# Eight small copies in the forget branch instead of one large copy ahead of all units

## The chip, the cores and the metric

The kernel runs on 8 cores of one Trainium2 chip. The work is split by queries: each core takes one tile of 128 of the 1024 time steps and computes its rows of the result from start to end, with no exchange between cores. The metric is the device time of the slowest core. Engines are named as in the profile: PE (TensorE matmul), PEld (TensorE weight load), DVE (VectorE), ACT (ScalarE), POOL (GpSimd), SP (SyncE, which issues transfers). ACT issues transfers too; what its sequencer does is listed as ACTq, and the transfers it issues run on queue q10, those of SP on queue q1. Both queues are served by the core's same 16 DMA engines.

## The reference

One encoder layer on x (1024 x 1024, float32):

```
h = RMSNorm(x);  proj = h @ w_in        # q, k, v of three branches, forget logits, gates
A: differential attention, 4 heads (two maps each), softmax(s + bias_a), o = (p0 - lam * p1) @ v, sub-norm
B: chunked band attention, 8 heads, own chunk + 8 before, softmax(s + bias_b[head]) @ v
C: forgetting attention, 8 heads, softmax(s + c_q - c_k) @ v,  c = cumsum(log_sigmoid(f))
x = x + (sum of gate_i * (o_i @ w_br_i)) @ w_out
x = x + SwiGLU(RMSNorm(x));  return RMSNorm(x)
```

The bias of A and of B depends only on the distance between key and query. For B it is `rel_table[clip(distance)]`, one table for each of the 8 heads; every row of the 128 queries needs the same vector of 767 values, read from a start that moves by one from row to row.

## The kernel before, in words

Every core holds its normalised and transposed input in SBUF, split into a high and a low float32r part, since each product is made of three passes (L1132, L1133, L1134). Weights stream through a ring of 8 slots of 512 KB: SP loads a slot (L484, tile w_raw), ACT rounds it to the high part (L584, w_hi), DVE (L877) or POOL (L544) subtracts for the low part (w_lo), and PE waits for that.

One list of steps, written by `make_steps`, is walked by every engine; each engine does its own part of each step in that order and waits on semaphores. The list begins with transposes of the input (ht), the value products of branch A (v), the forget logits (forget), the query product (q). Then come 12 units, each of one or two heads: units 0 to 3 are branch A, 4 to 7 are branch C (the forget branch), 8 to 11 are branch B (the band). In a unit, PE computes keys for the next unit (k), the scores (sc, L1276), transposes the softmax output (t, L1177) and multiplies by the values (pv, L1301 and L1302). The keys are stacked in SBUF by two transfers for each half (L522, L523, k_stack<-k_stack): the scores of a unit wait until all four of its shifts have landed (L1262). After the units come gates, branch products, the output product and the feed-forward part, which PE and the weight stream fill.

The biases of A and B reach SBUF by a detour. ACT and DVE make one vector for each head (t5_vec, rel_vec) early, and ACT stores them to DRAM (L691, L692, vec_a_dram and vec_b_dram). Since each of the 128 query rows reads its vector from another start, the vectors are copied 128-fold into DRAM (L700 to bias_a_dram, 4 heads of 1151 values; L701 to bias_b_dram, 8 heads of 767 values). These two copies are issued after the step v(A, 4). Later `load_bias(u)` fetches for unit u a skewed window of that copy into the tile bias (L644 for A, L647 for B; L650 fetches the cumulative sums for C). `load_bias(0)` stands after the step v(A, 7), and waits until the semaphore bias_stored is 32, so for both copies. The other calls stand at the end of the ACT part of each sc step. For A and B, POOL then adds the key mask (L556), and behind that in its order stand the low parts of weight slots.

ACT works strictly in order, and what its sequencer waits for holds everything behind it: in the step after v(A, 7) these are the high part of a weight slot (L584), and the evacuation of the forget logits (L709) that DVE (L946) needs before the PSUM bank is free for PE's next product (q of A, L1132). At the end of unit 7 the instructions behind `load_bias(8)` are the second half of the keys of unit 8 (L626, L627), the high part of the transposed probabilities (L615, tile probs_t_hi) which pv(7, 0) needs, and three weight slots.

## Time and profile before

| | |
|---|---|
| time, median of 3 runs | 604.94 us (604.13 to 635.52) |
| profiled execution, span of the slowest core (core 4) | 595.3 us |
| spans of the 8 cores | 588.7 to 595.3 us |
| PE busy | 517.7 us, 87% |
| DVE busy | 331.3 us, 56% |
| ACT busy | 300.3 us, 50% |
| POOL busy | 202.2 us, 34% |
| DMA | 110.90 MB, mean 186 GB/s |

The profile has the span of the profiled execution, and no time of its own for what lies around it; the median of the runs is 9.6 us above that span. PE is busy for 87% of the span, so the question for any change is where its remaining 78 us of idle time lie and what ends them. The chain of waits gives the share of the span by what the end depended on: the page names PE with 52%, DMA with 17%, and of that 7% for the one transfer bias_b_scratch<-vec_b_scratch.

### The profile page before, as it was taken

How to read it: one execution, taken by the hardware profiler on the slowest of the kernel's cores; microseconds unless marked ns; L12 is line 12 of the kernel's file. 1: busy time of each engine (PE TensorE's matmuls, PEld its weight loads, DVE VectorE, ACT ScalarE, POOL GpSimd, SP SyncE). 2: the span in 40 equal slices, each digit the busy share in tenths (PEclk: the TensorE clock that was granted, in tenths of full speed). 3: DMA queues.
4: the chain of work that ended last, by engine and by line, in shares of the span. 5: the costliest groups of instructions: out<-in, count | busy, mean ns of one | idle time of the engine just before them, and what ended most of it. 6: DMA issues, size and time to landing. Idle time of an engine off the chain costs nothing.

```text
span 595.3 us, 6768 instructions; the slowest of 8 cores (588.7 to 595.3 us)
## 1 busy us (share of the span) xinstructions
PE 517.7 (87%) x2497; PEld 418.6 (70%) x2497; DVE 331.3 (56%) x460; ACT 300.3 (50%) x459; POOL 202.2 (34%) x88
## 2 busy tenths in 40 slices
PE   1999942987988999999989999997796879999994
PEld 1768812866767888888888888886675666777773
DVE  2765501184555531154486124654677988888874
ACT  3554302543454431154456135565694658777783
POOL 0100103313314301111036026563776343565662
PEclk9999985998999999999999999999698989999998
DMA  8961999435434800364448019569695869999990
GB/s 221 258 229 22 127 159 245 148 97 144 128 88 138 248 1 0 141 178 139 107 109 266 1 54 323 164 203 271 190 330 182 275 220 311 323 348 347 332 349 36
DMA packets 34888, 110.90 MB, mean 186 GB/s; under 512 B 5164, under 2 KB 7596, under 8 KB 34088
## 3 DMA queue, kind: packets, MB, share of 16 engines
q1 hardware_dynamic: 32000, 95.39, 51.4%
q10 hardware_dynamic: 2856, 15.08, 11.1%
q8 instruction: 20, 0.33, 0.2%
q14 instruction: 12, 0.10, 0.1%
HBM read 98.85 MB, written 6.10 MB: 176 GB/s over the span
## 4 chain that ended last, share of the span: by engine, by line
PE 52%; DMA 17%; DVE 12%; ACT 8%; issue 4%; POOL 4%; ACTq 0%; SPq 0%; DVEq 0%; POOLq 0%
PE ps L1132 15%; PE ps L1134 14%; PE ps L1133 14%; DMA w_raw<-in_weights 8%; DMA bias_b_scratch<-vec_b_scratch 7%; POOL w_lo L544 4%; DVE w_lo L877 3%; ACT w_hi L584 3%; PE ps L1177 3%; PE ps L1276 2%; PE ps L1301 2%; PE ps L1302 1%; PE ps L1277 1%; ACT probs L745 1%; DMA x_all<-in_x 1%
## 5 line engine op out<-in xcount | busy, mean ns | idle before, releaser
L544 POOL TENSOR_TENSOR w_lo<-w_raw,w_hi 128x1024 fp32r<-128x1024 f32 x66 | 176.1, 2675 | 360.3 <-ACT w_hi L584 359.8
L584 ACT ACTIVATE w_hi<-w_raw 128x1024 fp32r<-128x1024 f32 x146 | 149.1, 1054 | 50.2 <-DMA w_raw<-in_weights 26.2
L877 DVE TENSOR_TENSOR w_lo<-w_raw,w_hi 128x1024 fp32r<-128x1024 f32 x80 | 143.5, 1818 | 39.7 <-ACT w_hi L584 39.3
L1132 PE MATMUL ps<-w_hi,h_hi 128*128 128x512 f32 x328 | 135.7, 414 | 29.5 <-DVE forget L946 19.1
L1133 PE MATMUL ps<-w_lo,h_hi 128*128 128x512 f32 x328 | 131.4, 401 | 0.0
L1134 PE MATMUL ps<-w_hi,h_lo 128*128 128x512 f32 x328 | 131.2, 400 | 0.0
L1132 PEld LDWEIGHTS ps<-w_hi,h_hi 128*128 128x128 f32 x328 | 63.9, 195 | 48.2 <-issue 35.2
L1134 PEld LDWEIGHTS ps<-w_hi,h_lo 128*128 128x128 f32 x328 | 63.7, 194 | 14.2
L1132 PE MATMUL ps<-h_hi,w_hi 128*128 128x512 f32 (+2 forms) x192 | 71.9, 375 | 0.6 <-DVE k_stack L985 0.6
L1133 PEld LDWEIGHTS ps<-w_lo,h_hi 128*128 128x128 f32 x328 | 64.0, 195 | 11.9
L1134 PE MATMUL ps<-h_hi,w_lo 128*128 128x512 f32 (+2 forms) x192 | 70.2, 366 | 0.0
L1133 PE MATMUL ps<-h_lo,w_hi 128*128 128x512 f32 (+2 forms) x192 | 70.2, 366 | 0.0
L941 DVE TENSOR_TENSOR v_split<-ps,v_split 128x512 fp32r<-128x512 f32 x21 | 14.5, 692 | 70.1 <-ACT v_split L696 70.1
L696 ACT ACTIVATE v_split<-ps 128x512 fp32r<-128x512 f32 x21 | 12.6, 598 | 79.2 <-PE ps L1134 79.2
L626 ACT ACTIVATE k_stack<-ps 64x512 fp32r<-64x512 f32 (+2 forms) x24 | 12.9, 539 | 57.6 <-PE ps L1277 26.2
L1132 PEld LDWEIGHTS ps<-h_hi,w_hi 128*128 128x128 f32 x192 | 36.6, 191 | 6.0 <-issue 1.0
L1134 PEld LDWEIGHTS ps<-h_hi,w_lo 128*128 128x128 f32 x192 | 36.5, 190 | 5.3
L1133 PEld LDWEIGHTS ps<-h_lo,w_hi 128*128 128x128 f32 x192 | 36.6, 191 | 4.8
L1002 DVE CUSTOM_DVE_ANT_0 probs<-ps,bias 128x1024 f32<-128x1024 f32 (+1 forms) x24 | 25.6, 1087 | 19.4 <-PE ps L1277 12.8
L1301 PE MATMUL ps<-v_split,probs_t_hi 128*128 128x128 f32 (+1 forms) x136 | 31.8, 276 | 4.5 <-DVE probs_t_lo L887 3.7
L556 POOL TENSOR_TENSOR bias<-bias,key_mask 128x640 f32<-128x640 f32 (+1 forms) x12 | 24.8, 2085 | 22.1 <-DMA bias<-bias_b_scratch 22.1
L1301 PEld LDWEIGHTS ps<-v_split,probs_t_hi 128*128 128x128 f32 x136 | 26.0, 191 | 8.6 <-DVE probs_t_lo L887 7.7
(172 smaller groups left out, 657.4 us busy)
## 6 DMA issues: line engine op xcount, KB each, us to landing
w_raw<-in_weights SPq DMA_DIRECT2D x146, 512.0 KB, 6.1
k_stack<-k_stack SPq DMA_DIRECT2D x32, 256.0 KB, 5.5
x_all<-in_x SPq DMA_DIRECT2D x8, 512.0 KB, 11.9
bias<-neg_c_scratch ACTq DMA_DIRECT2D x4, 1024.0 KB, 6.1
bias_b_scratch<-vec_b_scratch ACTq DMA_DIRECT2D x1, 3068.0 KB, 40.9
bias<-bias_b_scratch ACTq DMA_DIRECT2D x4, 640.0 KB, 6.5
bias_a_scratch<-vec_a_scratch ACTq DMA_DIRECT2D x1, 2302.0 KB, 22.6
bias<-bias_a_scratch ACTq DMA_DIRECT2D x4, 512.0 KB, 4.3
```

The lines of the kernel that those rows point to most:

```text
L544: nc.gpsimd.tensor_tensor(w_lo[:, r, :], w_raw[:, r, :], w_hi[:, r, :].bitcast(F32), ALU.subtract).then_inc(w_low[r], 1)
L556: last = nc.gpsimd.tensor_tensor(bias[:, m, 0:width], bias[:, m, 0:width], mask[:, T - width:T], ALU.add)
L584: nc.scalar.activation(w_hi[:, r, :], w_raw[:, r, :], ACT.Copy).then_inc(w_high[r], 1)
L626: nc.scalar.activation(k_st[0:HD, 0, cols], src[0:HD, 0:width], ACT.Copy)
L877: nc.vector.tensor_tensor(w_lo[:, r, :], w_raw[:, r, :], w_hi[:, r, :].bitcast(F32), ALU.subtract).then_inc(w_low[r], 1)
L941: nc.vector.tensor_tensor(v_view(b, t, 1), proj_bank(step).rearrange("p (m f) -> p m f", m=A_HEADS if b == A else B_HEADS), v_view(b, t, 0 ...
L1002: nc.vector.tensor_tensor_reduce(out=row_view(b, probs[:, m, 0:width]), in0=scores_view(b, m), in1=row_view(b, window), scale=-1.0, scalar ...
L1132: nc.tensor.matmul(out, s_hi, m_hi, start=first, stop=False)
L1133: nc.tensor.matmul(out, s_hi, m_lo, start=False, stop=False)
L1134: return nc.tensor.matmul(out, s_lo, m_hi, start=False, stop=last)
L1177: done = nc.tensor.transpose(turn_bank(name)[:, j * P:(j + 1) * P], src, ident[:, :])
L1301: nc.tensor.matmul(dst, pt_hi[:, x, :], v, start=x == 0, stop=False)
```

## The change

The large copy of B's vectors (L701) goes away from the start. Instead ACT issues eight copies of one head each (128 rows of 767 values), two of them in each of units 4 to 7 (branch C), behind the two exponentials of the unit and ahead of `load_bias(u + 1)`. `load_bias` now waits for bias_stored at 16 in branch A (the copy of A's vectors alone), and at 144 in branch B (that copy and all eight pieces).

```diff
                 act.wait_ge(scores_read, slots_before(u))
                 if b == A:
-                    act.wait_ge(bias_stored, 32)
+                    act.wait_ge(bias_stored, 16)
                     src = bass.AP(bias_a_dram.tensor, n * A_VEC + P - 1, [[A_HEADS * A_VEC - 1, P], [1, T]])
                     act.dma_start(bias[:, 0, :], src).then_inc(bias_loaded, 16)
                 elif b == B:
+                    act.wait_ge(bias_stored, 16 * (1 + B_HEADS))
...
                     if step == ("v", A, 4):
                         act.wait_ge(vec_stored, 32)
                         act.dma_start(bias_a_dram, bass.AP(vec_a_dram.tensor, 0, [[0, P], [A_VEC, A_HEADS], [1, A_VEC]])).then_inc(bias_stored, 16)
-                        act.dma_start(bias_b_dram, bass.AP(vec_b_dram.tensor, 0, [[0, P], [B_VEC, B_HEADS], [1, B_VEC]])).then_inc(bias_stored, 16)
...
+                    if b == C:
+                        for head in (2 * (u % 4), 2 * (u % 4) + 1):
+                            act.dma_start(bias_b_dram[:, head, :], bass.AP(vec_b_dram.tensor, head * B_VEC, [[0, P], [1, B_VEC]])).then_inc(bias_stored, 16)
                     if u + 1 < UNITS:
                         load_bias(u + 1)
```

The first place is ACT between the steps v(A, 4) and v(A, 5), before and then after the change (after it, lines 646 to 700 of before stand one lower in the file, so with a number one higher, those from 702 to 746 as they were, and what follows three higher).

```order
L696 ACTIVATE v_split<-ps 128x4x128 [waits proj_ready0]
L700 DMA bias_a_scratch<-vec_a_scratch 128x4604 [waits vec_stored]
L701 DMA bias_b_scratch<-vec_b_scratch 128x6136
L615 ACTIVATE h_hi<-ps 128x512 [waits turn_ready0]
L615 ACTIVATE h_hi<-ps 128x512 [waits turn_ready1]
L598 ACTIVATE square_out,ssq<-x_all 128x1024 [waits squared,x_loaded7]
L602 ACTIVATE root<-mean 128x1 [waits mean_done]
L696 ACTIVATE v_split<-ps 128x4x128 [waits proj_ready1]
L615 ACTIVATE h_hi<-ps 128x512 [waits turn_ready0]
L615 ACTIVATE h_hi<-ps 128x512 [waits turn_ready1]
```

```order
L697 ACTIVATE v_split<-ps 128x4x128 [waits proj_ready0]
L701 DMA bias_a_scratch<-vec_a_scratch 128x4604 [waits vec_stored]
L615 ACTIVATE h_hi<-ps 128x512 [waits turn_ready0]
L615 ACTIVATE h_hi<-ps 128x512 [waits turn_ready1]
L598 ACTIVATE square_out,ssq<-x_all 128x1024 [waits squared,x_loaded7]
L602 ACTIVATE root<-mean 128x1 [waits mean_done]
L697 ACTIVATE v_split<-ps 128x4x128 [waits proj_ready1]
L615 ACTIVATE h_hi<-ps 128x512 [waits turn_ready0]
L615 ACTIVATE h_hi<-ps 128x512 [waits turn_ready1]
L697 ACTIVATE v_split<-ps 128x4x128 [waits proj_ready0]
```

One row is gone, the issue of the copy of B's vectors; the rest keeps its order.

The second place is ACT at the end of unit 7, the last of the forget branch, and the start of what stands behind it: before, then after.

```order
L626 ACTIVATE k_stack<-ps 64x384 [waits scores_ready,proj_ready0]
L627 ACTIVATE k_stack<-ps 64x384
L745 ACTIVATE probs,rowsum<-probs,shift 128x1024 [waits shift_ready] x2
L647 DMA bias<-bias_b_scratch 128x2x640 [waits scores_read]
L626 ACTIVATE k_stack<-ps 64x256 [waits scores_ready,proj_ready1]
L627 ACTIVATE k_stack<-ps 64x256
L615 ACTIVATE probs_t_hi<-ps 128x512 [waits turn_ready1,pv_ready]
L615 ACTIVATE probs_t_hi<-ps 128x512 [waits turn_ready0]
```

```order
L626 ACTIVATE k_stack<-ps 64x384 [waits scores_ready,proj_ready0]
L627 ACTIVATE k_stack<-ps 64x384
L745 ACTIVATE probs,rowsum<-probs,shift 128x1024 [waits shift_ready] x2
L749 DMA bias_b_scratch<-vec_b_scratch 128x767 x2
L648 DMA bias<-bias_b_scratch 128x2x640 [waits bias_stored,scores_read]
L626 ACTIVATE k_stack<-ps 64x256 [waits scores_ready,proj_ready1]
L627 ACTIVATE k_stack<-ps 64x256
L615 ACTIVATE probs_t_hi<-ps 128x512 [waits turn_ready1,pv_ready]
L615 ACTIVATE probs_t_hi<-ps 128x512 [waits turn_ready0]
```

Two copies have come in ahead of the load for unit 8, and that load has a wait for bias_stored which it did not have. In units 4, 5 and 6 the same two copies stand ahead of the load from neg_c_scratch, which waits for nothing new. The order of SP and PE is the same in both kernels.

## Rows read from the trace of the kernel before

**Rows 1.** View of cores: us from first to last instruction, mean granted TensorE clock.

```profile
core 2: 594.0 us, clock 0.927
...
core 4: 595.3 us, clock 0.963
```

**Rows 2.** Chain of waits, 50 to 101 us: start us, us, what.

```profile
56.26 40.89 DMA bias_b_scratch<-vec_b_scratch
```

**Rows 3.** ACT (engine and queue) in order of time, 52 to 110 us: start, us, line.

```profile
55.65 0.56 ACTq L700 DMA_DIRECT2D bias_a_scratch<-vec_a_scratch  x1
...
97.24 0.35 ACTq L644 DMA_DIRECT2D bias<-bias_a_scratch  x1
97.65 1.06 ACT L584 ACTIVATE w_hi<-w_raw 128x1024 fp32r<-128x1024 f32 x1 [23.27 <-DMA bias_b_scratch<-vec_b_scratch]
```

**Rows 4.** PE in order of time, 60 to 140 us: start, us, line.

```profile
80.76 0.40 PE L1226 MATMUL ps<-h_hi,w_forget_both 128*40 128x512 f32 x1
...
100.23 0.76 PE L1132 MATMUL ps<-w_hi,h_hi 128*128 128x512 f32 x1 [19.08 <-DVE forget L946]
...
104.18 0.40 PE L1132 MATMUL ps<-w_hi,h_hi 128*128 128x512 f32 x1
104.41 0.40 PE L1133 MATMUL ps<-w_lo,h_hi 128*128 128x512 f32 x1
```

**Rows 5.** Page, part 6, DMA issues: queue, count, KB each, us to landing.

```profile
bias_b_scratch<-vec_b_scratch ACTq DMA_DIRECT2D x1, 3068.0 KB, 40.9
bias_a_scratch<-vec_a_scratch ACTq DMA_DIRECT2D x1, 2302.0 KB, 22.6
```

**Rows 6.** Stretches: length, busy us (count) PE PEld DVE ACT POOL, clock, DMA share, GB/s.

```profile
60.00:65.00 5.00, 5.00 (x28) 4.12 (x27) 3.49 (x6) 1.58 (x3) 0.00 (x0) 1.00 1.01 136
...
97.30:104.00 6.70, 3.77 (x9) 3.02 (x10) 2.77 (x3) 4.02 (x5) 5.22 (x2) 0.50 0.81 274
```

**Rows 7.** Line view of L700, core 2: us to landing.

```profile
DMA to landing us min/median/max: 15.6/15.6/15.6
```

**Rows 8.** Line view of L484, its four issues between 73 and 79 us.

```profile
DMA to landing us min/median/max: 24.5/25.6/27.4
```

**Rows 9.** Stretches in the first forget unit, columns as in group 6.

```profile
255.00:257.00 2.00, 2.00 (x11) 1.65 (x10) 1.06 (x2) 1.38 (x4) 0.00 (x0) 1.00 0.60 156
...
263.00:265.00 2.00, 2.00 (x21) 2.00 (x20) 0.16 (x1) 0.31 (x1) 0.93 (x1) 1.00 1.04 250
```

**Rows 10.** Line view of L523 (key shift), 260 to 263, then 298 to 302 us.

```profile
L523 SPq DMA_DIRECT2D k_stack<-k_stack x1: 592/592/592, 261.9 to 261.9; - x1
DMA to landing us min/median/max: 5.0/5.0/5.0
...
L523 SPq DMA_DIRECT2D k_stack<-k_stack x1: 607/607/607, 300.0 to 300.0; - x1
DMA to landing us min/median/max: 6.4/6.4/6.4
```

**Rows 11.** PE in order of time, 269 to 319 us.

```profile
269.70 0.45 PE L1276 MATMUL ps<-k_stack,q_stack 128*128 128x512 f32 x1
...
307.55 0.45 PE L1276 MATMUL ps<-k_stack,q_stack 128*128 128x512 f32 x1
...
317.40 0.30 PE L1301 MATMUL ps<-v_split,probs_t_hi 128*128 128x128 f32 x1 [0.24 <-issue]
```

**Rows 12.** ACT in order of time, 310 to 320 us.

```profile
312.24 0.38 ACTq L647 DMA_DIRECT2D bias<-bias_b_scratch  x1
...
314.12 0.38 ACT L626 ACTIVATE k_stack<-ps 64x256 fp32r<-64x256 f32 x1
```

**Rows 13.** Line view of L647, its one issue between 312 and 318 us.

```profile
DMA to landing us min/median/max: 4.8/4.8/4.8
```

**Rows 14.** Stretches after the last forget unit, columns as in group 6.

```profile
315.00:318.00 3.00, 2.76 (x16) 2.08 (x14) 2.92 (x6) 3.00 (x5) 0.93 (x1) 1.00 1.05 288
...
321.00:324.00 3.00, 2.29 (x11) 1.59 (x11) 2.66 (x5) 1.56 (x3) 2.76 (x3) 1.00 1.00 355
```


## Prediction

> **What bounds the kernel now.** I read the view of cores first, then the chain of waits, then ACT and PE in order of time where the chain leaves PE, then the transfers. The slowest core is core 4 with a span of 595.3 us [rows 1], 9.6 us below the median of the runs, 604.94 us. I make the sum against that span and carry the 9.6 us over unchanged.
>
> The chain holds one long piece that is no engine's work: the copy of B's vectors, issued at 56.26 us, 40.89 us to landing [rows 2]. Who waits for it is ACT. Its load for unit 0 starts at 97.24, and the row behind it, a weight slot, shows 23.27 us of idle time put down to this copy [rows 3]. PE follows: its last forget product starts at 80.76 and takes 0.40, its next product starts at 100.23 with 19.08 us idle before it, released by DVE [rows 4]. Unit 0 does not need B's vectors at all. It needs A's copy, issued at 55.65 [rows 3], 22.6 us to landing [rows 5], so at 78.25. Both copies run on one queue and the DMA engines are full with A's copy alone: share 1.01 at 136 GB/s [rows 6]. Taking B's copy away from behind A's therefore does not make A's much earlier, but removes all that comes after 78.25.
>
> **Term 1, the wait ahead of the units.** From the release at 97.24 to PE's start at 100.23 there are 3.0 us of ACT and DVE work [rows 3, 4]. With the release at 78.25 PE would start at 81.25, against 81.16 where it ran dry: 100.23 - 81.25 = 19.0 us gained. Then the clock. After the idle time PE ran at the lower of its two levels, 0.50 granted in 97.3 to 104 [rows 6]; the nine products from 100.23 to 104.18 took 3.95 us, and at the spacing of the next two (0.23 us, 104.18 to 104.41) [rows 4] nine take 2.05. Without the gap 1.9 us of that goes. Term 1 is **-20.9 us**.
>
> What is late next here? The first weight slot of the keys. Four loads issued between 73 and 79 us took 24.5 to 27.4 us to landing [rows 8], since they shared the engines with the copy of B's vectors. They now share them with the last 4.5 us of A's. PE wants that slot after four steps of the query product (24 products of 0.23, some 5.5 us), near 86.8. With A's copy out of the way at 78.25 and a rate of 274 GB/s, as soon as the copy was over [rows 6], 0.52 MB take 2 us; ACT and POOL still fit in. I cost it at nothing; without that cover it would be some us, and this is a rival below.
>
> **Term 2, the key shifts in the forget branch.** Each of units 4 to 7 now issues two pieces of 128 x 767 values, 0.785 MB together, at its end. The two issues take ACT's sequencer about 0.56 us each, as that of A's copy did [rows 3], behind exponentials that its engine still has in work, so nothing. But they stand in queue q10 ahead of the next load, and on the same engines as the key shifts. There the room is small. At 255 to 257 us the DMA share is 0.60, at 263 to 265 it is still 1.04 [rows 9]. The last shift of the first such unit is issued at 261.9 and lands 5.0 us later, at 266.9; that of the last is issued at 300.0 and lands 6.4 later, at 306.4 [rows 10]. The scores that wait for them start at 269.70 and 307.55 [rows 11]. The slack is 2.8 us in the first, 1.15 in the third, and I take the mean, 2.0, for the one between. The first stretch has 0.8 us of free engine time, the rest is full: what the pair needs of the engines, less 0.8, comes out as delay of the last shift.
>
> How long does the pair need the engines (call it p)? No row has such a small copy from DRAM to DRAM. Three bounds from full stretches: at A's rate, 136 GB/s [rows 6], p = 5.8 us. At the rate of B's own copy, 3.14 MB between A's landing at 78.25 and its own at 97.15 [rows 2, 5], so 166 GB/s, p = 4.7. At the best rate of a load from DRAM to SBUF, 355 GB/s [rows 14], p = 2.2. I take 4.7, since it is the same copy with the same source and target, only cut up; the others are the ends. The delay is then 3.9 us, the stalls 1.1, 1.9 and 2.75: **+5.75 us** (0.25 at the lower end; 9.05 at the upper). The load of C's sums is delayed as well, but is wanted only with the first scores, behind the shifts, and I cost it at nothing.
>
> A's copy took 15.6 us on core 2 and 22.6 on core 4 [rows 5, 7], so its rate is not one number for all cores. The Trainium skill, page HBM Reference (Specifications), says that the two cores of a domain share its bandwidth. By that rule two cores that copy their pieces at the same moment would both be at the slow rate: p = 5.8, and a sum of 603.7 us. The two landings are what one would then see, though no row tells which cores are a pair.
>
> **Term 3, the wait at the end of unit 7.** The last two pieces are issued at once ahead of `load_bias(8)`, which waits for them. Before, this load was issued at 312.24 and ACT went on with the keys at 314.12 [rows 12]; it landed after 4.8 us [rows 13]. Its 128 x 2 x 640 values are 0.655 MB, at 355 GB/s [rows 14] 1.85 us of these 4.8, so 2.95 are fixed. The engines are full from then on with weights and shifts, share 1.05 in 315 to 318 [rows 14]; I add a third of p for that (between nothing and half of p). The pair lands at 312.24 + 2.95 + 4.7 + 1.6 = 321.5, and ACT goes on 7.4 us later than it did. Queued behind it are keys, high parts of the probabilities and three weight slots. PE wants the probabilities for pv(7, 0) at 317.40, and there it had only 0.24 us of idle time [rows 11]: no slack, the 7.4 us are all on the path. A gap of this size costs the clock as in term 1: +1.9 us. Together **+9.3 us** (3.3 without a change of clock at the lower end; 9.8 + 1.9 = 11.7 at the upper). POOL's mask waits for the load behind that and holds two low parts, some 3 us later against ACT than before; PE reaches these slots about 3 us after they were ready, so I cost it at nothing.
>
> **The sum.** -20.9 + 5.75 + 9.3 = -5.85 us: a span of about 589.4, a time of **599.1 us**. With both ends at once, -20.9 + 3.55 = -17.35 gives 587.6 us, and -20.9 + 20.75 = -0.15 gives 604.8.
>
> One thing takes some of it away: core 2 ended at 594.0 with a lower mean clock [rows 1] and an A copy that landed earlier [rows 7], so it has less to gain and may be the slowest core next, up to 3 us above core 4.
>
> **Rivals.**
> - *The pieces are cheap.* With p from 2.2 to about 3.2 us the shifts still fit and the wait in unit 7 is 3 to 5 us: 587.6 to 592.8 us. For it: the engines move loads at 288 and 355 GB/s in this part of the program [rows 14], and only the large copies at 136. Against it: those large copies have the very source and target of the pieces. The Trainium skill gives a price on the page DMA: Bandwidth & Descriptors (Anatomy of one DMA): about 2.0 us fixed and then 436 GB/s. By it the pair would land at 316.0, p would be 1.8 and the sum 585.9 us; the same page's rule to batch transfers to 1 MiB or more speaks against cutting the copy up. The trace did not keep to that price for A's copy, 22.6 us for 2.36 MB [rows 5].
> - *The pieces are dear, and the kernel is slower than before.* One mechanism: packets that all read the same 3 KB row and write rows far apart run slower than the long packets did. The losses are 3(p - 0.8) - 5.95 for the shifts and 1.33p + 2.97 for unit 7, together 4.33p - 5.4; they reach 20.9 us at p = 6.1 us. From there it is slower; p = 8 gives 29.2 us of losses and 613 us. For it: A's own rate gives 5.8 already, and cores copy at once. Against it: B's own copy was faster than A's.
> - *Term 1 is paid out only in part*, since the weight slot of the keys lands late: with 5 us lost there the time is 604 us. The loads of rows 8 show how slow these slots can be; but their cause goes away.
> - *The change does not lift the wait*: A's copy ends no earlier than B's did, because what filled the engines was not B's copy. 605 to 612 us. The landing at 78.25 speaks against it.
>
> **Chances.** The forecast (593 to 605 us) 0.50; cheap pieces 0.27; dear pieces 0.14, of it 0.03 beyond 617 us; term 1 in part 0.06; wait not lifted 0.03. Two per cent, 12.1 us, is about what a measurement of this kernel can tell from no change. Faster than 592.8 us: 0.27. Slower than 617.0: 0.03. Between: 0.70. The range is 588.5 to 607 us: it holds the forecast, nearly all of the cheap case and the lower part of the dear one.
>
> **What would show it.** After: no wait of ACT for a copy of B ahead of unit 0 and PE idle there under 1 us, with no stretch at clock 0.50 behind it (term 1); in units 5 to 7 the scores (L1276) waiting for k_stack<-k_stack, 1 to 3 us each (term 2); in unit 7 ACT idle some 7 us with the cause L749, and PE idle as long before L1301 (term 3). The landing times of L749 tell p: about 8 us for the first pair if I am right, 5 if they are cheap, over 10 if dear. The prediction is wrong if the shifts turn out to be served ahead of the pieces, or if the pair of unit 7 lands by 317.

## The result and the profile after

In the first series of runs the changed kernel takes 614.14 us in the median of 11 runs (607.17 to 630.45), the kernel before 605.74 us (11 runs, 604.13 to 635.52). The ratio is 1.010, 95% interval 1.006 to 1.014: slower by about 1%, inside the 2% that count as no change. Two later series with the same two kernels gave 1.0025 (0.9977 to 1.0073) and 0.9989 (0.9939 to 1.0040). So the change costs about 1% or makes no difference that these runs can tell. The gain of 5.85 us that I forecast is in none of the three, and 614.14 lies above my range of 588.5 to 607. In some executions the cores of one or both dies show a lower granted clock and take longer; the ratios leave these out, the medians do not, and seven of the profiles below are of such executions (both repeats of the change, no copy of B, the whole copy in v(C, 0), pieces that nobody waits for, and the first ones of two heads in one and of load first).

The profiled execution took 607.97 us, near the fastest of its 11, with a span of 606.2; it explains the kernel at its better end. Its time lies 1.8 us above its span. In the 191 executions of this case that have both figures the distance is 1.8 to 3.7 us, so the execution profiled before, with a span of 595.3, took some 597 to 599 us (an estimate), and was 6 to 8 us faster than the median of its kernel; the fastest of that kernel's 79 runs took 600.88. The two profiles are an uncommonly fast execution before and a fast one after, and the difference of their spans is not the price of the change. View of cores after:

```profile
core 3: 606.2 us, clock 0.959
...
core 6: 589.9 us, clock 0.967
...
die 0 (median of its cores): 603.8 us, clock 0.959
die 1 (median of its cores): 594.0 us, clock 0.967
```

Before, the slowest core was core 4 with 595.3 us [rows 1] and core 3 took 593.9. Now core 3 is last with 12.3 us more, while core 4 is at 596.2. The 16 us between the cores (6.6 before) are the first sign: a gain and several losses, and the losses differ from core to core.

**Ahead of unit 0 the wait is gone.** ACT of core 3 in order of time, 72 to 82 us; under it the line view of L484, its four issues between 73 and 75 us:

```profile
73.75 0.35 ACTq L644 DMA_DIRECT2D bias<-bias_a_scratch  x1
74.15 1.06 ACT L584 ACTIVATE w_hi<-w_raw 128x1024 fp32r<-128x1024 f32 x1 [0.24 <-issue]
77.02 0.59 ACT L709 ACTIVATE forget<-ps 8x512 f32<-8x512 f32 x1 [1.81 <-PE ps L1229]
```

```profile
DMA to landing us min/median/max: 4.8/10.2/12.2
```

A's copy was issued at 55.2 and landed 18.5 us later, at 73.7, and the load for unit 0 followed at once. Where ACT had 23.27 us of idle time before [rows 3], it has 0.24. The weight slots behind it land after 4.8 to 12.2 us, not 24.5 to 27.4 [rows 8], and ACT now waits for PE, not PE for ACT.

**In the forget branch PE waits four times.** PE of core 3, the four idle stretches over 2 us between 240 and 345 us:

```profile
254.44 0.77 PE L1279 MATMUL ps<-k_stack,q_stack 128*128 128x512 f32 x1 [7.71 <-issue]
282.18 0.77 PE L1279 MATMUL ps<-k_stack,q_stack 128*128 128x512 f32 x1 [5.86 <-issue]
308.29 0.77 PE L1279 MATMUL ps<-k_stack,q_stack 128*128 128x512 f32 x1 [5.10 <-issue]
326.07 0.45 PE L1304 MATMUL ps<-v_split,probs_t_hi 128*128 128x128 f32 x1 [6.26 <-DVE probs_t_lo L890]
```

These are the scores of units 5, 6 and 7 (L1276 before) and pv(7, 0). Before, none of them had an idle stretch over 2 us on this core, nor on core 4 [rows 11]. The view names "issue" as the releaser of the first three, which means that it found none; a transfer has to be looked for by hand. The line view of L523, the last key shift of a unit, for the shifts ahead of the first and of the third of these scores:

```profile
L523 SPq DMA_DIRECT2D k_stack<-k_stack x1: 591/591/591, 238.8 to 238.8; - x1
DMA to landing us min/median/max: 15.6/15.6/15.6
...
L523 SPq DMA_DIRECT2D k_stack<-k_stack x1: 852/852/852, 295.5 to 295.5; - x1
DMA to landing us min/median/max: 12.7/12.7/12.7
```

238.8 + 15.6 = 254.4 and 295.5 + 12.7 = 308.2: the scores start with the landing. The one between was issued at 268.0 and took 14.1, so 282.1. Before, such shifts took 5.0 and 6.4 us [rows 10]. The medians of the page hide the three late shifts and show the load behind each pair; part 6 after:

```profile
k_stack<-k_stack SPq DMA_DIRECT2D x32, 256.0 KB, 5.9
...
bias<-neg_c_scratch ACTq DMA_DIRECT2D x4, 1024.0 KB, 15.0
bias_b_scratch<-vec_b_scratch ACTq DMA_DIRECT2D x8, 383.5 KB, 9.6
```

The median of all 32 shifts barely moved (5.5 before), since most of them meet no piece. The load of C's sums, issued right behind each pair in units 4 to 6, went from 6.1 us on the page before (core 4) to 15.0 on this one (core 3), and from 6.3 to 12.4 on the mean of the cores.

**How the transfers stand behind each other.** ACT's and SP's queues of core 3 around the first pair, each row from the timeline of its engine:

```profile
231.68 0.50 ACTq L749 DMA_DIRECT2D bias_b_scratch<-vec_b_scratch  x1
232.22 0.60 ACTq L749 DMA_DIRECT2D bias_b_scratch<-vec_b_scratch  x1
232.91 0.53 ACTq L651 DMA_DIRECT2D bias<-neg_c_scratch  x1
```

```profile
232.97 0.60 SPq L522 DMA_DIRECT2D k_stack<-k_stack  x1
233.61 0.80 SPq L523 DMA_DIRECT2D k_stack<-k_stack  x1
```

Their landings, from the line views in the order of issue: 9.5 and 12.9 us for the pieces, 16.1 for the load, 15.5 and 16.7 for the shifts. On the clock of the trace that is 241.2, 245.1, 249.0, 248.5 and 250.3. Shifts on another queue, issued 0.7 us behind the pieces, land 3.4 us after them, and the second half of the shifts (issued at 237.8 and 238.8) lands last.

Stretches of core 3 (length, busy us and count of PE, PEld, DVE, ACT, POOL, then clock, DMA share, GB/s):

```profile
241.00:246.70 5.70, 5.70 (x39) 5.07 (x38) 1.64 (x4) 1.40 (x3) 0.00 (x0) 1.00 0.97 209
246.70:254.40 7.70, 0.03 (x1) 0.00 (x0) 0.28 (x1) 0.31 (x1) 0.00 (x0) 0.68 0.76 166
254.40:262.00 7.60, 7.56 (x23) 6.13 (x24) 4.30 (x8) 3.35 (x5) 0.00 (x0) 0.65 0.05 5
```

While PE waits, the DMA engines work; as soon as it goes on they are idle (0.05). And behind the wait PE runs 7.6 us at a granted clock of 0.65, so partly at the lower of its two levels. Each of the four waits is followed by such a stretch (0.65, 0.69, 0.61, 0.67).

**Unit 7.** ACT of core 3, 312 to 324 us:

```profile
313.98 1.11 ACTq L749 DMA_DIRECT2D bias_b_scratch<-vec_b_scratch  x2
...
322.32 0.38 ACTq L648 DMA_DIRECT2D bias<-bias_b_scratch  x1
322.80 0.38 ACT L626 ACTIVATE k_stack<-ps 64x256 fp32r<-64x256 f32 x1 [6.96 <-DMA bias_b_scratch<-vec_b_scratch]
```

The pair, which lands after 6.0 and 7.7 us here, holds `load_bias(8)` until 322.3, and behind it the keys and probs_t_hi. PE stands 6.26 us ahead of pv(7, 0).

**The account on core 3.** Start of the scores of some units, from the PE timelines of both kernels:

| | unit 0 | 4 | 5 | 6 | 7 | 8 | end |
|---|---|---|---|---|---|---|---|
| before | 125.29 | 247.39 | 266.56 | 285.81 | 304.43 | 356.29 | 593.9 |
| after | 104.66 | 227.39 | 254.44 | 282.18 | 308.29 | 370.54 | 606.2 |
| difference | -20.6 | -20.0 | -12.1 | -3.6 | +3.9 | +14.3 | +12.3 |

The first 20.6 us are the wait taken away. From unit 4 to 8 each of the four intervals loses 7.9, 8.5, 7.5 and 10.4 us, 34.3 in all: 24.9 are the idle times above, and the other 9.3 us follow them, about 2.3 for each, as PE comes back at the lower clock. On core 4 the same intervals lose 3.5, 2.6, 3.8 and 10.0 us. The wait in unit 7 costs the two cores the same, the shifts do not. The idle time ahead of the scores of units 5 to 7 adds up to 12.1, 16.2, 15.3, 18.7 us on cores 0 to 3 and 6.9, 3.8, 6.8, 6.9 on cores 4 to 7. The 2.0 us that core 3 wins back behind unit 8 need not be the change's: from 450 us on it ran at a granted clock of 0.80 in the profile before, and at 0.90 and then 0.99 in the one after.

The mean of the eight cores has the same account. Unit 0 begins 18.8 us earlier (14.9 to 24.0), the stretch from unit 4 to unit 7 takes 72.0 us instead of 57.0, that from unit 7 to unit 8 62.0 instead of 52.2, and all that follows 236.8 instead of 236.9.

### The profile page after: what moved, and what is told of

Read it like the earlier page. It is cut to its first block, busy times and chain, and to the rows that moved or that the text cites. A ratio compares the mean times of both kernels' runs of the same rounds, so it can differ in the third digit from the quotient of the medians.

```text
span 606.2 us, 6779 instructions; the slowest of 8 cores (589.9 to 606.2 us)
## 1 busy us (share of the span) xinstructions
PE 524.0 (86%) x2497; PEld 424.5 (70%) x2497; DVE 326.2 (54%) x460; ACT 301.8 (50%) x459; POOL 196.3 (32%) x88
## 2 busy tenths in 40 slices
DMA packets 35896, 110.90 MB, mean 183 GB/s; under 512 B 5276, under 2 KB 7708, under 8 KB 35224
## 3 DMA queue, kind: packets, MB, share of 16 engines
q10 hardware_dynamic: 3864, 15.08, 12.4%
## 4 chain that ended last, share of the span: by engine, by line
PE 59%; DMA 14%; DVE 10%; issue 7%; ACT 6%; POOL 3%; ACTq 0%; DVEq 0%; SPq 0%; POOLq 0%
PE ps L1135 16%; PE ps L1136 15%; PE ps L1137 15%; DMA w_raw<-in_weights 10%; PE ps L1180 3%; POOL w_lo L544 2%; PE ps L1304 2%; PE ps L1305 2%; PE ps L1279 2%; DVE w_lo L880 2%; ACT w_hi L584 2%; PE ps L1280 2%; DMA x_all<-in_x 2%; DMA bias_b_scratch<-vec_b_scratch 1%; ACT probs L745 1%
## 5 line engine op out<-in xcount | busy, mean ns | idle before, releaser
L544 POOL TENSOR_TENSOR w_lo<-w_raw,w_hi 128x1024 fp32r<-128x1024 f32 x66 | 170.2, 2582 | 362.0 <-ACT w_hi L584 361.2
L584 ACT ACTIVATE w_hi<-w_raw 128x1024 fp32r<-128x1024 f32 x146 | 151.1, 1056 | 42.0 <-DMA w_raw<-in_weights 41.0
L880 DVE TENSOR_TENSOR w_lo<-w_raw,w_hi 128x1024 fp32r<-128x1024 f32 x80 | 141.3, 1785 | 42.6 <-ACT w_hi L584 41.9
L1135 PE MATMUL ps<-w_hi,h_hi 128*128 128x512 f32 x328 | 133.4, 407 | 11.4 <-POOL w_lo L544 8.6
L1137 PE MATMUL ps<-w_hi,h_lo 128*128 128x512 f32 x328 | 129.7, 396 | 0.0
L1136 PE MATMUL ps<-w_lo,h_hi 128*128 128x512 f32 x328 | 129.5, 395 | 0.0
L1136 PEld LDWEIGHTS ps<-w_lo,h_hi 128*128 128x128 f32 x328 | 62.7, 191 | 11.5
L626 ACT ACTIVATE k_stack<-ps 64x512 fp32r<-64x512 f32 (+2 forms) x24 | 12.9, 539 | 87.7 <-PE ps L1282 36.1
L1304 PE MATMUL ps<-v_split,probs_t_hi 128*128 128x128 f32 (+1 forms) x136 | 33.3, 284 | 9.8 <-DVE probs_t_lo L890 9.2
L1279 PE MATMUL ps<-k_stack,q_stack 128*128 128x512 f32 (+1 forms) x48 | 21.5, 450 | 22.9 <-issue 20.4
L556 POOL TENSOR_TENSOR bias<-bias,key_mask 128x640 f32<-128x640 f32 (+1 forms) x12 | 24.9, 2091 | 37.5 <-DMA bias<-bias_b_scratch 37.5
## 6 DMA issues: line engine op xcount, KB each, us to landing
x_all<-in_x SPq DMA_DIRECT2D x8, 512.0 KB, 10.7
bias_a_scratch<-vec_a_scratch ACTq DMA_DIRECT2D x1, 2302.0 KB, 18.5
```

What stands on the lines that cost most here:

```text
L544: nc.gpsimd.tensor_tensor(w_lo[:, r, :], w_raw[:, r, :], w_hi[:, r, :].bitcast(F32), ALU.subtract).then_inc(w_low[r], 1)
L556: last = nc.gpsimd.tensor_tensor(bias[:, m, 0:width], bias[:, m, 0:width], mask[:, T - width:T], ALU.add)
L584: nc.scalar.activation(w_hi[:, r, :], w_raw[:, r, :], ACT.Copy).then_inc(w_high[r], 1)
L880: nc.vector.tensor_tensor(w_lo[:, r, :], w_raw[:, r, :], w_hi[:, r, :].bitcast(F32), ALU.subtract).then_inc(w_low[r], 1)
L1135: nc.tensor.matmul(out, s_hi, m_hi, start=first, stop=False)
L1136: nc.tensor.matmul(out, s_hi, m_lo, start=False, stop=False)
```

## The experiments

The ratios are to the kernel before, run on the same chip, with 95% intervals. "Score waits" is the idle time of PE ahead of the scores of units 5 to 7 (stretches of 1.5 us and more), "pv wait" that ahead of pv(7, 0), "piece" the median landing of a piece; all three are means over the 8 cores of the profiled execution. The three rows of the change itself show how much they vary, and each row is one execution, sometimes the fastest of its series.

| kernel | ratio | score waits | pv wait | piece |
|---|---|---|---|---|
| the change | 1.010 (1.006 to 1.014) | 10.8 | 5.8 | 7.4 |
| the change again | 1.0025 (0.998 to 1.007) | 15.3 | 6.7 | 8.5 |
| the change, third | 0.999 (0.994 to 1.004) | 10.1 | 6.5 | 7.5 |
| no copy of B | 0.971 (0.962 to 0.980) | 0 | 0 | |
| split wait only | 0.994 (0.991 to 0.997) | 0 | 0 | |
| whole copy in v(C, 0) | 0.964 (0.959 to 0.968) | 0 | 0 | |
| pieces, nobody waits | none | 9.5 | 0 | 7.1 |
| two heads in one, first | none | 3.2 | 4.6 | 6.3 |
| two heads in one, again | 0.985 (0.979 to 0.992) | 2.4 | 4.4 | 6.2 |
| own rows, first | 0.996 (0.992 to 1.001) | 5.0 | 6.0 | 6.2 |
| own rows, again | 0.998 (0.994 to 1.002) | 6.4 | 5.9 | 6.5 |
| load first, first | 0.996 (0.992 to 1.001) | 4.7 | 7.6 | 10.1 |
| load first, again | 0.996 (0.991 to 1.002) | 4.7 | 6.9 | 10.0 |
| behind the shifts | 0.971 (0.964 to 0.979) | 0 | 0 | 7.6 |
| only the last pair | 0.975 (0.968 to 0.983) | 0 | 7.3 | 6.9 (the others 7.6) |
| only three pairs | 0.982 (0.973 to 0.991) | 5.7 | 0 | 6.6 (the last pair 9.2) |
| scratch head by head | none | 10.5 | 6.6 | 7.5 |

### What the first wait is worth

**No copy of B at all.** All pieces and the wait for them go, and the loads of B read A's copy, so the band has wrong biases.

```diff
-                    act.wait_ge(bias_stored, 16 * (1 + B_HEADS))
-                    src = bass.AP(bias_b_dram.tensor, 2 * n * B_VEC + P - 1, ...)
+                    src = bass.AP(bias_a_dram.tensor, 2 * (n % 2) * A_VEC + P - 1, ...)
...
-                        for head in (2 * (u % 4), 2 * (u % 4) + 1):
-                            act.dma_start(bias_b_dram[:, head, :], ...).then_inc(bias_stored, 16)
```

> Left out: no copy of B's vectors is made at all; the loads of units 8 to 11 read A's copy instead (same bytes), and wait only for it. This is term 1 alone. If the prediction's term 1 holds and nothing is late behind it, the kernel is 20.9 us faster than before (ratio 0.965), with PE idle under 1 us ahead of unit 0, and no stall of the scores in units 5 to 7. Rival (term 1 is paid out only in part, because of the weight slot of the keys or of less waiting cores): 10 to 16 us faster (0.974 to 0.983), with PE waiting for w_lo or k_stack near 85 us.

0.971, 594.55 us in the median against 605.76. Term 1 alone, without any of the losses, is worth 17.7 us (12 to 23), against 20.9 forecast, 20.6 read off core 3 and 18.8 on the mean of the cores.

**The split wait without the pieces.** The large copy stays where it was and gets a semaphore of its own.

```diff
-                    act.wait_ge(bias_stored, 32)
+                    act.wait_ge(bias_stored, 16)
...
                 elif b == B:
+                    act.wait_ge(band_stored, 16)
...
-                        act.dma_start(bias_b_dram, ...).then_inc(bias_stored, 16)
+                        act.dma_start(bias_b_dram, ...).then_inc(band_stored, 16)
```

> The kernel before with the wait alone changed: the large copy of B's vectors stays early, but unit 0 waits for A's copy only, units 8 to 11 for B's (a semaphore of its own). Theory 1, transfers are served nearly in the order of their issue, so that the weight slots issued at 73.8 us still come behind the large copy: ACT goes on at 78, PE stops again near 87 us for the keys' slot until some 102, gain 5 to 7 us (0.988 to 0.992). Theory 2, the wait was all there was: gain 19 to 21 us (0.966).

0.994: only 3.8 us of the 20 (2 to 6), less than the 5 to 7 expected of this theory and far from the 19 to 21 of the other. The wait of ACT is gone and another has come. PE of core 3 at 104 us, the line view of its four weight loads issued between 73.1 and 74.9, and the chain of waits:

```profile
104.15 0.79 PE L1133 MATMUL ps<-h_hi,w_hi 128*128 128x512 f32 x1 [17.30 <-POOL w_lo L544]
```

```profile
DMA to landing us min/median/max: 27.5/30.0/31.2
```

```profile
73.08 27.52 DMA w_raw<-in_weights
100.62 1.06 ACT w_hi L584
101.75 2.35 POOL w_lo L544
```

The large copy, issued at 55.6, lands 44.7 us later, at 100.3, and the first weight load, issued 17.5 us behind it on the other queue, at 100.6. This is my rival of the late weight slot, shown where the large copy stays. In the change it does not appear, since the copy is out of the engines' way there. Taking the wait away is not enough; the bytes have to move too.

**The whole copy later.** One issue behind the step v(C, 0), ahead of all forget units.

```diff
+                    if step == ("v", C, 0):
+                        act.dma_start(bias_b_dram, ...).then_inc(bias_stored, 16)
...
-                    act.wait_ge(bias_stored, 16 * (1 + B_HEADS))
+                    act.wait_ge(bias_stored, 32)
```

> The large copy in one piece, but issued after the step v(C, 0), where the DMA engines lie idle for some 35 us during the value products of branch C; unit 0 waits for A's copy only. If the losses of the change come from what the pieces collide with, and not from their being copies, this keeps term 1 whole: 19 to 21 us faster than before (0.965 to 0.969), no stall of the scores. Rival (the copy takes over 30 us there and reaches the key shifts of unit 5, or slows the cores in another way): under 12 us faster (above 0.98).

0.964, 589.48 us: the lowest ratio of all, clearly better than both kernels; its interval overlaps those of no copy at all and of the pieces behind the shifts (0.971 each), so these three cannot be ranked. On core 1 the copy was issued at 184.4, and its first reader at 291.2. Its landing, and the stretches around its end:

```profile
DMA to landing us min/median/max: 23.1/23.1/23.1
```

```profile
190.00:195.00 5.00, 5.00 (x24) 4.14 (x23) 0.69 (x1) 3.57 (x5) 0.00 (x0) 1.00 0.77 119
...
200.00:205.00 5.00, 5.00 (x24) 4.14 (x23) 0.69 (x1) 0.60 (x1) 0.00 (x0) 1.00 0.97 229
205.00:210.00 5.00, 5.00 (x24) 4.14 (x23) 0.69 (x1) 0.60 (x1) 0.00 (x0) 1.00 0.02 5
```

The same bytes fill the engines for some 20 us, and PE is busy in all of it. The copy is not cheap here either; nobody waits behind it.

### The two losses, each alone

**Pieces that nobody waits for.** As the change, but the loads of B read A's copy and do not wait.

> The change with all eight pieces in their places, but nobody waits for them: the loads of units 8 to 11 read A's copy (same bytes). This takes term 3 out and leaves terms 1 and 2. From the trace of the changed kernel (core 3) PE idles 7.7 + 5.9 + 5.1 us ahead of the scores of units 5 to 7, and 6.3 us ahead of pv(7, 0) with a lower clock behind it. Theory (the wait in unit 7 costs its idle time and clock): 7 to 9 us faster than the changed kernel, so about 603 us against 611 (ratio to before 0.995 to 1.0). Rival (ACT's wait only takes the place of transfers that would be late anyhow, since the pieces still stand ahead of the load and the weights): at most 3 us faster than the changed kernel (1.005 and up).

612.46 us (605.26 to 626.51) against 605.76, with no interval: the time decides nothing between the two expectations. The trace does. The pv wait is gone, and in its place PE of core 1 waits for a weight slot a little later:

```profile
329.85 0.79 PE L1134 MATMUL ps<-w_hi,h_hi 128*128 128x512 f32 x1 [5.12 <-POOL w_lo L544]
```

So the pair of unit 7 delays the weights behind it also when nobody waits for its end: between 311 and 339 us PE waits 4.4 us for such slots on the mean of the cores, where the kernel without any copy of B has none from 225 to 352 us. The wait in unit 7 has a second cost standing behind it, as the rival had it.

**All pieces behind the shifts.** They are issued by SP, behind the last key shift at the ends of units 3 to 6.

```diff
+                    if half == 1 and 4 <= u <= 7:
+                        sp.wait_ge(vec_stored, 32)
+                        for head in (2 * (u - 4), 2 * (u - 4) + 1):
+                            sp.dma_start(bias_b_dram[:, head, :], ...).then_inc(bias_stored, 16)
```

> The eight pieces as in the change, two at a time, but issued by SP directly behind the second key shifts, at the ends of units 3 to 6: they then have the engines while these are idle before the next exponentials, and are landed long before unit 8. Theory (transfers are served nearly in the order of issue, so what counts is what stands behind a piece): shifts land in 5 to 7 us as before the change, no stall of the scores above 1 us, no wait of ACT in unit 7, 17 to 21 us faster than before (0.965 to 0.972). Rival (the pieces take so much of the engines that the next load or shifts collide with them wherever they stand): stalls of 2 to 4 us each remain, 5 to 12 us faster (0.98 to 0.99).

0.971, 591.09 us. No wait of PE of 1.5 us or more is left ahead of the scores or of pv(7, 0). DMA issues on core 3:

```profile
k_stack<-k_stack SPq DMA_DIRECT2D x32, 256.0 KB, 4.9
...
bias_b_scratch<-vec_b_scratch SPq DMA_DIRECT2D x8, 383.5 KB, 7.3
```

The eight pieces are the same transfers with the same number of packets, again two in each of four units (the ends of units 3 to 6), and they land no faster than in the change: 7.6 us on the mean of the cores against 7.4. What was wrong with them in the change was their place: 1 to 7 us ahead of the shifts in place of right behind, and for the last pair directly ahead of a load that waits for it.

**Only the last pair, only the first three.** In one kernel the pair of unit 7 stays as in the change and the others go to SP as above, at the ends of units 3 to 5 (ratio 0.975); in the other the three pairs of units 4 to 6 stay and the last goes to SP at the end of unit 3 (0.982). Short form of both edits:

```diff
-                    if b == C:
+                    if u == 7:          # first kernel; SP issues heads 0 to 5
+                    if b == C and u < 7:  # second kernel; SP issues heads 6 and 7
```

> Three pairs issued by SP behind the second key shifts at the ends of units 3, 4 and 5 (where they cost nothing), the last pair as in the change, issued by ACT in unit 7 directly ahead of the load that waits for it. This is term 3 alone on top of e8_behind_shifts (0.971). Theory (the wait is paid in full, with the clock behind it): PE idle 4.5 to 7.5 us ahead of pv(7, 0) on every core, no stall of the scores, 6.5 to 9.5 us slower than e8 (ratio to before 0.982 to 0.987). Rival (the value products of B come late in e8 as well, for their weights): under 3 us slower than e8 (below 0.976).

> The last pair issued by SP behind the second key shifts at the end of unit 3, the three pairs of units 4, 5 and 6 as in the change. This is term 2 alone on top of e8_behind_shifts (0.971). Theory (the shifts get the engines only when the pieces and the load of C's sums are through): stalls ahead of the scores of units 5 to 7 as in the changed kernel on the same chip, 2 to 8 us each on the slowest core, no idle time ahead of pv(7, 0), 8 to 20 us slower than e8 (0.984 to 1.004). My forecast had 5.75 us for it (0.981).

Each keeps its own wait and loses the other's. Only the last pair, core 3; only three pairs, core 1:

```profile
302.79 0.44 PE L1308 MATMUL ps<-v_split,probs_t_hi 128*128 128x128 f32 x1 [6.69 <-DVE probs_t_lo L894]
```

```profile
272.52 0.76 PE L1283 MATMUL ps<-k_stack,q_stack 128*128 128x512 f32 x1 [3.07 <-issue]
...
295.40 0.47 PE L1283 MATMUL ps<-k_stack,q_stack 128*128 128x512 f32 x1 [2.61 <-issue]
```

On this chip the change again stood at 1.0025. Taken off from that, the three pairs cost 0.027 or 16.7 us, and the last pair 0.021 or 12.5 us; with the two intervals of each difference that is about 11 to 22 and 6 to 19. The score waits of the second kernel, 5.7 us, are well under the 15.3 of the change on the same chip, though its three pairs are the same, and its profiled execution was the fastest of its four: executions differ in this.

Measured from the kernel with all pieces behind the shifts the times say less: 0.975 and 0.982 are only 2 and 6 us above its 0.971, which was taken on another chip. Here the expectations missed: 6.5 to 9.5 us were expected for the last pair, 8 to 20 for the three. The traces are clearer. Up to the scores of unit 8, on the mean of the cores, the last pair costs 10.6 us (62.1 from unit 7 to unit 8 against 51.5) and the three pairs 9.4 us (67.3 from unit 4 to unit 7 against 57.9). Behind unit 8 some of it comes back: the rest takes 236.9 and 237.2 us, and 240.2 in the kernel with all pieces behind the shifts.

> The changed kernel itself once more, so that the runs beside it have it on the same chip. In its first profile PE idled ahead of the scores of units 5, 6 and 7 by 0 to 7.7 us each, more on cores 0 to 3 than on 4 to 7. Theory (how long a pair takes depends on what else the memory serves at that moment, so it varies by core, chip and run): the ratio to before lies in 0.99 to 1.015, with stalls of 1.5 us and up on most cores, and 4.5 to 7.5 us ahead of pv(7, 0) on all. Rival (a fixed cost): 1.006 to 1.014 as before, with the stalls on the same cores.

The ratio came out at 1.0025 and the score waits at 15.3 us, the highest of the three profiles of this kernel. The stalls are not on the same cores either: 15.6 us on the mean of cores 0 to 3 and 15.0 on that of 4 to 7, and 10.6 and 9.7 in the third profile, where the first had 15.6 and 6.1.

### Why the pieces take so long

Three properties of the pieces could make them dear: the source is one row of 3 KB for all 128 (own rows), the target rows lie 24 KB apart (head by head), or there are too many transfers and packets for the bytes (two heads in one). A fourth candidate is their place in the queues (load first).

**Two heads in one transfer**, the same bytes in four issues:

```diff
-                        for head in (2 * (u % 4), 2 * (u % 4) + 1):
-                            act.dma_start(bias_b_dram[:, head, :], bass.AP(..., [[0, P], [1, B_VEC]]))
+                        head = 2 * (u % 4)
+                        act.dma_start(bias_b_dram[:, head:head + 2, :], bass.AP(..., [[0, P], [B_VEC, 2], [1, B_VEC]]))
```

> The change with the two pieces of a unit joined to one copy of 128 x 2 x 767 values: the same bytes from the same rows to the same places, half as many packets, each twice as long, and one issue. In the changed kernel (core 3) a pair lands 12.9 us after its first issue in unit 4 and PE idles 7.7, 5.9 and 5.1 us ahead of the scores. Theory P (the cost is per packet or per transfer): the copy lands after 7 to 9 us, the idle times fall by half, 8 to 12 us faster than the changed kernel (ratio to before 0.99 to 0.997). Theory B (the cost goes by bytes): nothing moves, within 3 us of the changed kernel (1.005 to 1.015).

> The joined pieces again (one copy of two heads for each unit), now beside the changed kernel on one chip. Theory P (packets or transfers cost, not bytes): lands in 5 to 8 us where the second piece of the changed kernel takes 9 to 13, stalls of the scores 1 to 3 us smaller each, 4 to 10 us faster than the changed kernel. Theory B (bytes): the same landing for the pair, stalls alike, within 3 us.

The first series had too few runs for a ratio (605.59 against 604.51 us, its runs from 591.96 to 613.72). The second gave 0.985, with the change itself at 1.0025 on the same chip: 10 us faster, the upper end of the 4 to 10 expected if packets or transfers cost. Both traces agree: score waits of 2 to 3 us, not 10 to 15. Page part 6 of the second:

```profile
bias_b_scratch<-vec_b_scratch ACTq DMA_DIRECT2D x4, 767.0 KB, 7.4
```

Since the two pieces of a pair are under way together, what this compares with is the whole pair, from its first issue to its last landing: on the mean of cores and units 6.2 us for the joined pair, and 9.2, 10.7 and 9.2 us in the three profiles of the change. The pages count 34888 packets in the kernel before, 35896 in the change and 35320 here: cutting the copy into eight adds 1008, cutting it into four adds 432. That is 144 packets for each transfer, whatever its rows hold (34744 in the kernel without any copy of B), so here packets and transfers are cut by the same factor, and which of the two costs is not shown.

**Own rows.** Each of the 128 copies reads another row, of A's copy, so that the band has wrong biases.

```diff
-bass.AP(vec_b_dram.tensor, head * B_VEC, [[0, P], [1, B_VEC]])
+bass.AP(bias_a_dram.tensor, 4 * head, [[A_HEADS * A_VEC, P], [1, B_VEC]])
```

> The change with another source for the pieces: row p of a piece is read from row p of A's copy (128 rows, each in another place) and no longer 128 times from one row of 3 KB. Same bytes, packets and targets; the bias of B is wrong values of the same shape. Theory S (the pieces are slow since all their packets read one row): pieces land in about 5 us, stalls of the scores fall under 2 us each, 12 to 20 us faster than the changed kernel (ratio to before 0.98 to 0.99). Theory W (the writes to DRAM, or any copy from DRAM to DRAM, set the rate): nothing moves, 1.005 to 1.015.

> The pieces read from 128 rows in different places (of A's copy; the bias values of B are then other ones), beside the changed kernel on one chip. Theory S (all packets reading one 3 KB row is part of the slowness): the slowest landing of a piece is 3 us or more earlier than in the changed kernel, and the kernel is 5 us or more faster than it. Theory W (it is the writing, or the packets): landings and time within 1 us and 3 us of it.

Score waits of 5.0 and 6.4 us instead of 10 to 15, a piece in 6.2 and 6.5 us instead of 7.4 to 8.5, and a time that cannot be told from the change on its own chip (0.998 against 0.999). The first of these profiles is of the fastest of its ten executions, so its short waits may be the execution's. The one source row has some part in the landing, less than the 3 us that the theory of the one row asked for, and none that can be told in the time.

**Scratch head by head**, so that the rows that one piece writes lie next to each other:

```diff
-bias_b_scratch (P, B_HEADS, B_VEC)
+bias_b_scratch (B_HEADS, P, B_VEC)
```

> The copy is laid out by head (8 x 128 x 767), so each piece writes one contiguous 0.39 MB and no longer 128 stretches of 3 KB, 24.5 KB apart; the loads of branch B then read rows 3 KB apart. Theory L (scattered rows of the target are part of the slowness): pieces land 2 us or more earlier, 5 us or more faster than the changed kernel. Rival (only the number of packets counts): within 3 us of it.

> The changed kernel, as the comparison on this chip for the three beside it. Its ratio to before was 1.010 and 1.003; the second piece of a pair landed after 9 to 14 us. Expected here: 1.00 to 1.012, stalls of 2 to 8 us ahead of the scores of units 5 to 7.

No difference in the trace: score waits 10.5 against 10.1 us, a piece in 7.5 against 7.5. Its time, 616.93 us from 3 runs, has no interval. The target's layout is not the cause of the slow landings.

**Load first.** In units 4 to 6 the load of C's sums is issued ahead of the pair, and the pair thereby 0.4 us later.

```diff
+                    if u + 1 < UNITS and u != 7:
+                        load_bias(u + 1)
                     if b == C:
                         for head in (2 * (u % 4), 2 * (u % 4) + 1): ...
-                    if u + 1 < UNITS:
+                    if u == 7:
                         load_bias(u + 1)
```

> The change with the load of C's sums issued ahead of the two pieces in units 4 to 6 (unit 7 as it was). Theory (the key shifts are what PE waits for; they are issued behind the pieces in either order, and get the engines when these are done): stalls of the scores as in the changed kernel, 4 to 7 us each, time within 3 us of it (1.005 to 1.015), while the load lands in 6 us instead of 15. Rival (the load that the pieces push back is what is waited for, or holds the shifts up): stalls fall by half or more, 8 us or more faster than the changed kernel.

> The load of C's sums ahead of the pieces again, beside the changed kernel on one chip. If the shifts behind wait for all transfers issued before them, the order among these changes nothing: stalls of the scores within 1 us of those of the changed kernel on the mean of the cores, time within 3 us. If the stalls shrink by 2 us or more each, it matters that the slow pieces start behind the load, with only a part of them ahead of the shifts.

Page part 6 of the second run, and the scores of unit 7 on its core 3:

```profile
bias<-neg_c_scratch ACTq DMA_DIRECT2D x4, 1024.0 KB, 5.5
...
bias_b_scratch<-vec_b_scratch ACTq DMA_DIRECT2D x8, 383.5 KB, 9.5
```

```profile
295.17 0.77 PE L1281 MATMUL ps<-k_stack,q_stack 128*128 128x512 f32 x1 [3.21 <-issue]
```

The load is back at 5.5 us, and the pieces pay for it: 10.0 us in place of 7.4 to 8.5 on the mean of the cores. The score waits halve (4.7 us in both profiles), where I had expected them unchanged. The time does not follow by more than the interval: 0.996 against 0.999 for the change on the same chip.

## Why the prediction was wrong

The prediction put the sum at -5.85 us; on the profiled executions it is +10.9 us (606.2 against 595.3), on core 3 alone +12.3. What lies between the span and the median of the runs, which I carried over at 9.6 us, came out at 7.9; only some 2 to 4 us of either lie around the span, the rest is that the profiled executions were faster than the median. With the ratios of the later two series the time would be near 606.5 and 604.3 us, inside the range, with waits in the trace that are no shorter: a hit there would have been luck.

1. **Term 1, the wait ahead of unit 0: right.** Forecast -20.9 for core 4, read -21.8 there (126.26 to 104.49 for the first scores), -20.6 on core 3 and -18.8 on the mean of the cores. Its signs came as listed: no wait of ACT for B's copy, no idle PE, weight slots in 4.8 to 12.2 us. Without any copy of B the kernel gains 17.7 us (12 to 23).
2. **Term 2, the key shifts: this step failed.** Place and mechanism were as forecast, the size was not: +5.75 us against 23.9 on core 3, 9.9 on core 4 and 15.0 on the mean of the cores; alone, in the kernel with only three pairs, it still costs 9.4. Two of its inputs were wrong, and one was left out.
   - The pair's engine time p. I took 4.7 us, the rate of the large copy as it ran alone behind A's. The first pair took 12.9 us to its last landing, where I had listed 8 for "right" and over 10 for "dear". Solving my own formula for the dear case, 4.33p - 5.4 = 34.3, gives p = 9.2 on core 3, and 5.8 for the 19.8 us that core 4 lost. That is no measurement of p, as it takes up the two inputs below as well; without the 5 us of the clock it is 8.0 on core 3, still beyond every row that I had, while core 4's is the upper end that I had kept (A's rate). Part of it is the cutting up: with two heads in one transfer the score waits add up to 2.4 and 3.2 us, under the 5.75 that I forecast for the three together.
   - What stands ahead of the shifts. I costed the load of C's sums at nothing, since it is wanted late. But at 233 us it was issued between the pieces and the shifts, with 1 MB to write, and its landing moved by 9 us with theirs. Putting it ahead of the pieces changed the score waits as well, to half. So its cost is not nothing; how much of the 24 us is its, no run isolates.
   - The clock. I charged 1.9 us for it in terms 1 and 3, and nothing in term 2, as my waits of 1 to 3 us were short. The real ones, 5 to 8 us on core 3, were each followed by PE at a granted clock of 0.61 to 0.69, and about 2.3 us each were lost. That is 5 of the 24 us in these three units.
3. **Term 3, the wait in unit 7: right in size.** +9.3 forecast; alone, in the kernel with only the last pair, it costs 10.6 us up to unit 8. In the change the interval of unit 7 loses 10.4 us on core 3, of which some 2.3 are the clock behind the third score wait, and 10.0 on core 4; ACT idle 6.96 us with the cause L749 and PE 6.26 us ahead of pv(7, 0), against 7.4. What I had not seen is that the pair delays the weights too: with nobody waiting for it, PE waits for a weight slot instead.
4. **Nothing was late next on the way to unit 0: right**, and for the reason given. The kernel with the split wait alone shows the alternative: 17.3 us of PE waiting for the very slot that I named.
5. **The slowest core.** I expected core 4, or core 2 up to 3 us above it. I read rows of both and made the sum with one p for all. With one core losing 34.3 us and another 19.8, the slowest one sets the time, so the sum should have been made with the worst core's p.

The dear rival is what happened, at a loss of 34.3 us on the slowest core against the break-even of 20.9. I gave it 0.14, because the large copy of B ran faster than A's. Its cause as I told it, one row read by all packets and targets far apart, is not what the runs show: the layout of the target makes no difference in the trace, the single source row has a part in the landings but none that the time shows, while the number of transfers or packets (0.985 against 1.0025) and above all their place (0.971) do. What I had from the Trainium skill, page DMA: Bandwidth & Descriptors (Anatomy of one DMA), was the opposite rival. The page fits its price to transfers that GpSimd issues, and these came from ACT; by it a piece of 0.393 MB would land in 2.9 us, as an estimate. The trace does not agree: 6.0 to 12.9 us on core 3, and 7.3 us in the median where they stood behind the shifts.

What stays open: why the later series give 1.0025 and 0.999 where the first gave 1.010, with waits in the trace that are no shorter (15.3 and 10.1 us against 10.8); why the waits of one kernel differ so much between executions and cores (in the first profile twice as long on one die as on the other, in the later two alike); and what makes the three pairs wait 5.7 us alone and 10 to 15 in the change.

## What to carry to other kernels

A copy takes its time of the DMA engines wherever it is put; here it cost nothing where PE did not have to wait for a transfer issued behind it, on either queue, while it landed (some 23 us for the whole copy). So look for a stretch with an idle DMA share and the nearest reader far away, here v(C, ...) for the whole copy or right behind the key shifts for the pieces. Cutting the copy up cost nothing that shows where nobody waited behind the pieces (0.971); where PE did, eight transfers cost more than four (1.0025 against 0.985). And splitting the wait on a semaphore counted for two transfers gave 3.8 us here, with the second one's bytes moved as well some 20.

## What the runs showed of the hardware

- **Landings nearly in the order of issue, across queues.** Pieces issued on ACT's queue at 231.7 and 232.2 land at 241.2 and 245.1; shifts issued on SP's queue at 233.0, of 256 KB and 5 to 6 us otherwise, land at 248.5. With the large copy 17.5 us ahead of them on the other queue weight loads took 27.5 to 31.2 us, and the first landed just behind the copy (100.6 and 100.3); without it they took 4.8 to 12.2. With the same pieces behind them the shifts took 4.9 us on core 3, against 5.2 before. That a second queue keeps a small transfer from waiting for a large one is not borne out by any of these.
- **The same bytes in half as many transfers.** Two heads together, 0.785 MB written, land in 6.2 and 6.3 us on the mean of the cores; as two transfers of 0.393 MB they take 9.2 to 10.7 us from the first issue to the last landing.
- **A large copy inside DRAM keeps its slow rate in an empty stretch too**: 3.14 MB in 23.1 us on core 1 (18.9 to 23.7 on the eight cores) with PE busy and few other transfers, so 136 GB/s (133 to 166), about the rate that A's copy had [rows 6].
- **The price of a wait is the wait and the clock behind it.** Behind each of four waits of 5.1 to 7.7 us on core 3 PE ran at a granted clock of 0.61 to 0.69 for the stretch read, and the intervals lost 9.3 us more than the waits.
